# The final norm of a two-block transformer kernel, done token tile by token tile

## The diff under test

For the last norm, ScalarE takes the squares of tile 0 as soon as tile 0 is added and those of tile 1 as soon as tile 1 is. VectorE makes mean, epsilon and inverse for each tile when its squares are there, ScalarE takes each tile's root by itself, and VectorE scales each tile after its own root. The load of the gain row is issued from ScalarE's queue in the fifth of the 22 steps of `ffn2_1` (`f == 4`). After its last step there, ScalarE takes a root of two columns into an unused place of `stats`, which brings in the table of the root. The stores' own code is the same.

```diff
+        last_stage = f"ffn2_{LAYERS - 1}"
...
                     if f:
                         round_ahead(down_chunk(n0, f - 1))
+                    if f == 4 and r == last_stage:
+                        e.wait_ge(*W("rms_spread", r))
+                        e.dma_start(gain_row, a["gain_rows"][1]).then_inc(*M("gain_loaded", 1, by=16))
                 round_ahead(down_chunk(n0, n_f - 1))
+                if r == last_stage:
+                    e.activation(stats[:, 60:62], rms_of("att_scale"), ACT.Sqrt)
...
-            def token_norm(n, ready):
-                for t in range(TT):
-                    e.wait_ge(*ready(t))
-                e.dma_start(gain_row, a["gain_rows"][n]).then_inc(*M("gain_loaded", n, by=16))
-                inverse_rms(f"final{n}", resid, scratch[3], ready)
+            def last_norm(r):
+                for t in range(TT):
+                    square_sums("final1", resid, scratch[3], t, W("fed", r, t))
+                for t in range(TT):
+                    s = rms_of("final")[:, t:t + 1]
+                    e.wait_ge(*W("inverse_square", "final1", t))
+                    e.activation(s, s, ACT.Sqrt).then_inc(*M("inverse_rms", "final1", t))
...
-            token_norm(1, lambda t: W("fed", f"ffn2_{LAYERS - 1}", t))
+            last_norm(last_stage)
...
+            def last_norm():
+                for t in range(TT):
+                    s = rms_of("final")[:, t:t + 1]
+                    e.wait_ge(*W("squares", "final1", t))
+                    settled(e.tensor_scalar(s, s, 1.0 / D, EPS, ALU.mult, ALU.add))
+                    e.reciprocal(s, s).then_inc(*M("inverse_square", "final1", t))
+                e.wait_ge(*W("gain_loaded", 1))
+                for t in range(TT):
+                    e.wait_ge(*W("inverse_rms", "final1", t))
+                    e.scalar_tensor_tensor(work[:, t, :], resid[:, t, :], rms_of("final")[:, t:t + 1], gain_row, ALU.mult,
+                                           ALU.mult).then_inc(*M("out_normed", t))
...
-            inverse_rms("final1")
-            token_scales(1, work, gain_row, "out_normed")
+            last_norm()
```

## The computation

```python
def second_block(x, ...):
    for l in range(DEPTH_2):
        ...
        x = x + 0.5 * swiglu(rmsnorm_2(x, ffn2_norm[l]), ffn2_w1[l], ffn2_w3[l], ffn2_w2[l])
    return rmsnorm_2(x, final_norm)

def rmsnorm_2(x, g):
    y = x * lax.rsqrt(jnp.mean(x * x, axis=-1, keepdims=True) + EPS)
    return y * g
```

## Baseline

| what | value |
|---|---|
| median of three runs | 1943.96 us (1940.89 to 1945.07) |
| the profiled execution's own time | 1944.64 us |
| its span | 1942.8 us |
| granted TensorE clock, mean | 0.969 |
| TensorE matmul busy | 1787.9 us (92%) |
| VectorE busy | 1080.1 us (56%) |
| ScalarE busy | 765.6 us (39%) |
| DMA, mean over the span | 220 GB/s |
| DMA engines' busy share in the last four of 40 slices (48.6 us each) | 50%, 50%, 40%, 0% to 9% |
| the two stores, 512 KB each | median 2.7 us from issue to landing |
| the load of the gain row, 512 KB | 3.7 us from issue to landing |

### Its profile

How to read it: one execution, slowest core, us unless ns; L and a number is a source line. 1 busy time by engine, 2 the same in 40 slices (tenths; PEclk the granted TensorE clock), 3 DMA queues, 4 the chain that set the end, 5 groups by cost and what they waited for, 6 DMA issues and landing times.

```text
span 1942.8 us, 23596 instructions
## 1 busy us (share of the span) xinstructions
PE 1787.9 (92%) x9558; PEld 1361.5 (70%) x9558; DVE 1080.1 (56%) x1468; ACT 765.6 (39%) x1121; POOL 38.2 (2%) x32
## 2 busy tenths in 40 slices
PE   7988899999898799998989899999999798999997
PEld 6856444443343388878789788878888778878886
DVE  5654311111010277777855477777777776447775
ACT  6444111111010254445445444454445644554443
POOL 0000000000000000000200000000000020000000
PEclk9977899999999999999999999999999899999999
DMA  9415699999999955554345245555555434525540
GB/s 338 146 44 197 248 421 421 421 422 421 421 421 421 393 174 195 195 173 158 109 152 174 87 157 190 194 173 174 195 191 170 144 109 155 183 74 173 195 153 33
DMA packets 194976, 428.16 MB, mean 220 GB/s; under 512 B 9888, under 2 KB 136112, under 8 KB 170288
## 3 DMA queue, kind: packets, MB, share of 16 engines
q1 hardware_dynamic: 192976, 422.92, 59.7%
q10 hardware_dynamic: 1888, 3.67, 0.6%
HBM read 425.52 MB, written 1.05 MB: 220 GB/s over the span
## 4 chain that ended last, share of the span: by engine, by line
PE 72%; DMA 12%; DVE 9%; ACT 4%; issue 3%; DVEq 0%; SPq 0%; ACTq 0%
PE loose_banks L567 17%; PE loose_banks L571 9%; PE bank L546 8%; PE bank L547 7%; PE bank L548 7%; DMA arena<-in_expert_w 7%; PE loose_banks L879 6%; DMA lent<-in_expert_w 4%; PE loose_banks L916 3%; DVE chunk_lo L1576 2%; PE loose_banks L546 2%; PE loose_banks L548 2%; PE loose_banks L547 2%; PE loose_banks L612 1%; ACT chunk_hi L1167 1%
## 5 line engine op out<-in xcount | busy, mean ns | idle before, releaser
L1576 DVE TENSOR_TENSOR chunk_lo<-arena,chunk_hi 128x1024 fp32r<-128x1024 f32 x416 | 509.7, 1253 | 164.2 <-ACT chunk_hi L1167 161.6
L567 PE MATMUL loose_banks<-normed_T,chunk_hi 128*128 128x512 f32 x1408 | 497.1, 397 | 4.6 <-DVE normed_T L1619 4.6
L1167 ACT ACTIVATE chunk_hi<-arena 128x1024 fp32r<-128x1024 f32 x416 | 424.3, 1051 | 137.9 <-PE bank L548 71.8
L571 PE MATMUL loose_banks<-normed_T,chunk_lo 128*128 128x256 f32 x1408 | 365.4, 280 | 0.0
L567 PEld LDWEIGHTS loose_banks<-normed_T,chunk_hi 128*128 128x128 f32 x1408 | 258.9, 188 | 56.3 <-issue 5.6
L571 PEld LDWEIGHTS loose_banks<-normed_T,chunk_lo 128*128 128x128 f32 x1408 | 266.5, 189 | 15.6
L546 PE MATMUL bank<-chunk_hi,mix_T_hi 128*128 128x512 f32 x512 | 203.3, 397 | 11.7 <-issue 6.2
L547 PE MATMUL bank<-chunk_lo,mix_T_hi 128*128 128x512 f32 x512 | 200.7, 392 | 0.0
L548 PE MATMUL bank<-chunk_hi,mix_T_lo 128*128 128x512 f32 x512 | 200.6, 392 | 0.0
L1407 ACT ACTIVATE scratch<-scratch 128x256 f32<-128x256 f32 x88 | 36.8, 418 | 323.1 <-DVE scratch L2077 323.1
L1999 DVE TENSOR_TENSOR scratch<-scratch,loose_banks 128x512 f32<-128x512 f32 x16 | 11.0, 688 | 210.3 <-issue 204.7
(11 more groups left out here) (338 smaller groups left out, 2485.8 us busy)
## 6 DMA issues: line engine op xcount, KB each, us to landing
arena<-in_expert_w SPq DMA_DIRECT2D x156, 1024.0 KB, 26.4
arena<-in_ffn_w SPq DMA_DIRECT2D x132, 1024.0 KB, 5.3
arena<-in_w_in SPq DMA_DIRECT2D x32, 1024.0 KB, 6.9
lent<-in_expert_w SPq DMA_DIRECT2D x24, 1024.0 KB, 26.0
arena<-in_xa_wkv SPq DMA_DIRECT2D x16, 1024.0 KB, 5.3
arena<-in_w_out SPq DMA_DIRECT2D x12, 1024.0 KB, 5.0
k_T<-in_expert_w SPq DMA_DIRECT2D x12, 1024.0 KB, 26.7
arena<-in_xa_wq SPq DMA_DIRECT2D x8, 1024.0 KB, 4.9
```

Of the source, the lines that this page charges most:

```text
L567: return e.matmul(halves, w.hi[:, k, :], src.both[:, k, :, :], start=(k == 0), stop=(k == DT - 1), skip_group_check=True)
L571: return e.matmul(halves[:, 0, :], w.lo[:, k, :], src.hi[:, k, :], start=False, stop=False, skip_group_check=True)
L1167: e.activation(chunk_part(c, chunks[c % CHUNKS].hi), chunk_source(c), ACT.Copy).then_inc(*M("chunk_hi", c))
L1576: e.tensor_tensor(lo, chunk_source(c), hi.bitcast(F32), ALU.subtract).then_inc(*M("chunk_lo", c))
```

## Measured

Change in run time: -0.31%.

| | kernel before | kernel after |
|---|---|---|
| median of seven runs each | 1943.80 us (1940.04 to 1945.11) | 1936.71 us (1934.56 to 1938.91) |
| span of the profiled execution | 1942.8 us | 1937.1 us |
| mean granted clock there | 0.969 | 0.975 |
| first add of the last feed-forward starts at | 1930.11 us | 1927.31 us |
| from there to the end of the span ("the tail") | 12.69 us | 9.79 us |

The ratio of the kernel after to the kernel before is 0.9969, with a 95% interval of 0.9957 to 0.9981. That is 3.7 to 8.4 us less, and the profiled executions lie 5.7 us apart. Only 2.90 us of these 5.7 us are in the tail, where the change acts. The other 2.80 us were gained before the first add, where both kernels do the same work; only the load of the gain row is added there.

A forecast was written before the change was run, and what follows sets the result against it. TensorE bounds the kernel as a whole, but the change acts on the last 12 us, a VectorE, ScalarE and store chain. Earlier squares (1.7 us) plus table load and root (1.1 us) save 2.8 us: 1941.2 us, range 1938.5 to 1943.8.

The forecast's parts named there:

- The mechanism and its size: Last norm, after TensorE stops: squares of tile 0 under tile 1's add, table load in ScalarE's free time; scalings 2.8 us earlier.
- One term: Last norm's gain row: landing 3.7 us after 1932.87 it wasn't last, so loading it early gives only the 0.35 us issue.
- The sum of 2.8 us: Tail: 1.7 us of earlier squares (overlap and 0.35 us issue) plus 1.1 us of table load and root beyond the inverse.
- The rival: Fifth step of last feed-forward: row's 512 KB and issue delay a weight chunk and TensorE, about 1946 us; slower: 0.06.
- the last step, from the tail to the total: Whole kernel: all behind moves 2.8 us earlier, 0.14%, giving 1941.2 us, with runs scattering by about 2 us either way.

## Looking back

### Why the prediction was right in the tail and wrong in the total

**The main cause of the gain, and the one part of it that the change made, is a tail shorter by 2.9 us.** The medians of seven runs each stood 7.1 us apart. The other 4.2 us did not come back when both kernels were run again, and what differs there lies ahead of the first add, in stages that the change leaves alone. From the first add of the last feed-forward's output to the end of the program the kernel took 12.69 us before and 9.79 us after, and 12.71 and 9.80 us when both kernels were run again. Run again on another chip with 12 and 17 runs, the kernel after stood at a ratio of 0.9985 (0.9975 to 0.9995), 3.0 us below the kernel before by the means.

**The mechanism and its size were right.** The prediction said that ScalarE's squares of tile 0 would run under VectorE's add of tile 1, that the load of the root's table (1.28 us) would fall into ScalarE's free time, and that the scalings would start 2.8 us earlier. They start 4.15 us after the first add instead of 7.09 us, 2.94 us earlier. Of the 0.14 us more, 0.09 us is the inverse of a single tile, 0.31 us from the end of the squares (1931.15) to the scaling (1931.46) where 0.4 us had been put down; the other 0.05 us is that the squares end 3.84 us after the first add and not 3.89 us. With only the table load put back behind the squares the tail grew by 1.31 us, and with only the squares of tile 0 held until both tiles are added by 1.29 us.

The Trainium skill, page "ScalarE: Activation LUTs", section "What ACT_TABLE_LOAD costs", states 1283 ns for the load and about 1380 ns for a drain, some 2.66 us for every switch. The trace agrees on the load, 1.28 us, but not on the sum: with the load back behind the squares the root started 0.01 us after it ended (1930.23 and 1930.24), and the tail grew by 1.31 us, so the measurement decides.

**One term was read too narrowly.** The prediction said that loading the gain row early gives only the issue of 0.35 us, since the row wasn't last before. Moved early alone, it gave 0.34 us, so for the kernel before that is right. But with the other parts in place the row becomes last: with only its load put back behind the last add, the tail was 11.89 us instead of 9.79 us, and the scalings waited 1.94 us for it. The sum of 2.8 us came out because the early row was in the change; without it, only 0.8 us of the 2.9 us was left (12.69 less 11.89). That the sum held here is luck as far as this term goes: its reason was read from the old order of the work.

**The rival did not happen.** The strongest way to slower in the prediction was that the row's 512 KB and its issue, in the fifth step of the feed-forward, hold up a chunk of weights and TensorE. The feed-forward took between 194.68 and 194.72 us in all eight profiles, five with the early row and three without it.

**What failed is the last step, from the tail to the total.** The prediction took 2.8 us off 1943.96 us, expected 1941.2 us, and said that runs scatter by about 2 us either way. The measured median was 1936.71 us, under the lower bound of 1938.5 us, and 7.1 us under the kernel before. It had also given 0.67 to a change within 0.2% and 0.27 to the gain of over 0.2% that was measured (a ratio of 0.9969, with an interval of 0.9957 to 0.9981). The term that was mis-sized is the scatter, and with it the starting point. The kernel before ran from 1937.5 to 1945.1 us over all its runs, 3.8 us either way, and its means were 1941.4 us over 35 runs on one chip and 1941.9 us over 17 on another, 2.5 and 2.1 us under the median of three that the sum began with. Of the miss of 4.5 us (1941.2 against 1936.7), some 2.2 us is this starting point (1943.96 against a mean of 1941.7 us over 59 runs), 0.1 us is the tail, and 2.1 us is that the seven runs of the kernel after came out under what 1941.7 less 2.9 gives, 1938.8 us; twelve later runs of it had a mean of just that.

**Where the scatter comes from is shown in part.** The same program spanned 1942.8 us in one execution and 1936.8 us in another, with tails of 12.69 and 12.71 us. One part of the scatter goes with how long TensorE spends at 1.2 GHz instead of 2.4 GHz: in five windows of 10 us in the mixer the mean granted clock was 0.62 and 0.79, with the mixer's first add at 173.8 and 170.9 us, and one spell in the last cross-attention goes with 115.0 us instead of 113.4 us. That accounts for some 3 us of the 6 us between the two executions of one program. The rest lies in the experts (1.7 us, with a mean clock of 0.98 both times and the DMA engines busy for 97% of the stage), the first feed-forward and the recurrent layers, and its cause stays open. All of it comes ahead of the norm that was changed.

The Trainium skill, page "TensorE: Matmul & The Clock Gate", section "What's actually happening", states of a kernel's start that the number of slow matmuls of one and the same kernel varies from run to run. The traces show such a difference far behind the start as well: the program of before has the low level in the window 1700 to 1725 us in one execution (0.93) and not in the other (1.00).

**The gain upstream is not the change's.** Three kernels that do the same work as the kernel after up to the last feed-forward, each with one part of the change put back (the row's load, the table's load, the squares behind both adds), came out at ratios of 0.9998, 0.9991 and 0.9996, with lower bounds of 0.9988, 0.9983 and 0.9987. With 3 us gained upstream as well they would have stood 3.8, 4.6 and 4.6 us below the kernel before, at 0.9980, 0.9976 and 0.9976. The two comparisons of before and after together, 24 (7 and 17) and 19 (7 and 12) runs, have means of 1942.15 and 1938.08 us, 4.1 us apart; with a scatter of about 2.2 us that is 2.7 to 5.4 us, which holds 2.9 us. A gain upstream of under 1 us could not be told from the scatter. Why the first seven runs of the kernel after were so quick (none over 1938.91 us) stays open beyond that: only one of them was profiled.

### What to carry to other kernels

Read a change to the end of a kernel from the end: take the time from the last event that both kernels share to the end of the span, and compare the stages ahead of it to see how much of a difference in total belongs to scatter. A transfer that is "not last" is so only in the old order: when the work beside it shrinks, ask when it would land in the new order. Where a program's executions scatter over 7.6 us, as here, three runs don't fix its starting point to 0.1%, and the range of a forecast has to be as wide as the scatter.

### What was not expected of the hardware

- The parts of the change overlap: taken out one at a time, the early load of the row, the early load of the table and the early squares cost 2.10, 1.31 and 1.29 us, 4.70 us together, where the whole change is worth 2.90 us, and the early row put in alone gives 0.34 us.
- The clock's spells show as steps in a stage's time: the last cross-attention took 113.3 to 113.5 us in three profiles (mean clock 1.00) and 115.0 to 115.2 us in five (0.99), with nothing between, while the last feed-forward, with the clock at its high level throughout, repeated within 0.04 us.
- The gain row's 512 KB took 5.5 us to land beside the weights in step five, against 3.7 us at the idle end of the kernel before, and no stage grew by it.
